# Softmax maxima in one pass, and layer 0's out-projection streamed between the heads

### What is the reference?

```python
# layer 0: 8 latent-attention heads (A) and 8 band-attention heads (B, with a bias by relative position)
h = h + concat(heads(A), heads(B)) @ ev_w_out          # 1024 x 1024
h = h + swiglu(rmsnorm(h), gate, up, down)             # hidden 2752
# layer 1: 8 differential heads, each with two softmaxes
a = softmax(q0 k0) - lam * softmax(q1 k1);  o = rmsnorm(a @ v)
h = h + concat(o) @ od_w_out
h = h + top-2-of-8 expert swiglu(rmsnorm(h))           # hidden 3584
```

### What was edited?

Scores: the pass that scales and adds the mask or bias and the two maxima behind it become one `tensor_tensor_reduce` for each of the two column ranges, which writes the negated sum and its minimum; the exponential takes scale -1. Layer 0: in MLA heads VectorE copies the transposed probabilities instead of ScalarE; each head's output is normed by itself; each pair of heads (a chunk of 128 columns) is transposed, copied and split between later heads, and six of the eight chunks are multiplied by the out-projection there, half a chunk in each pass from pass 10 on, where the unread products stood. This takes PSUM banks: from unit 8 on the scores have one bank, from head 4 on the transposed probabilities and the outputs have one each. Layer 1: two unread products a pass instead of three, and the low parts of two out-projection units at other places.

```diff
+        CHUNK_BANK = 1
+        ALONE_SCORES, ALONE_P = 8, 4
         DIFF_LAG, TURN_LAG, VALUE_LAG = 2, 3, 5
+        CHUNK_TURN, CHUNK_USE = VALUE_LAG + 2, VALUE_LAG + 4
+        STREAMED = DC - 2
...
         def score_bank(unit):
-            return SCORE_BANKS[unit % len(SCORE_BANKS)]
-        def output_bank(layer, n):
-            per, width = (2, 2 * C_DH) if layer else (4, A_V)
-            return 4 + n // per % 2, [t * per * width + n % per * width for t in range(TT)]
+            if unit < 16:
+                return unit % 2 if unit < ALONE_SCORES else 0
+            return SCORE_BANKS[unit % 16 % len(SCORE_BANKS)]
+        def score_before(unit):
+            if unit < 16:
+                return unit - (2 if unit <= ALONE_SCORES else 1)
+            return unit - len(SCORE_BANKS)
+        def p_bank(head):
+            return 2 if ALONE_P <= head < 16 else 2 + head % 2
+        def p_before(head):
+            return head - (1 if ALONE_P < head <= 16 else 2)
+        def output_bank(n):
+            return 4 + n // 2 % 2, [t * 4 * C_DH + n % 2 * 2 * C_DH for t in range(TT)]
+        def head_output(n):
+            bank = 4 + n % 3 if n < ALONE_P else 3
+            return ps[:, bank, 0:TT * A_V].rearrange("p (t d) -> p t d", t=TT)
+        def chunk(x, c):
+            return x[:, c, :].rearrange("p (t n) -> p t n", t=TT)
...
                 act.wait_ge(max_ready, unit + 1)
-                act.activation(s[:, slot, 0:P], s[:, slot, 0:P], ACT.Exp,
+                act.activation(s[:, slot, 0:P], s[:, slot, 0:P], ACT.Exp, scale=-1.0,
                                bias=negmax[:, u, 0:1], accum_out=psum_l[:, u, 0:1])
-                act.activation(s[:, slot, P:384], s[:, slot, P:384], ACT.Exp,
+                act.activation(s[:, slot, P:384], s[:, slot, P:384], ACT.Exp, scale=-1.0,
                                bias=negmax[:, u, 1:2], accum_out=psum_l[:, u, 1:2]).then_inc(exp_done, 1)
...
+            def turn_chunk(c):
+                act.wait_ge(chunk_psum, c + 1)
+                act.activation(chunk(xT_hi, c), turned_chunk, ACT.Copy).then_inc(chunk_hi, 1)
...
+            for i in range(heads + CHUNK_TURN):
                 if i in (4, 7, 10):
                     split_to(out0 + i // 3)
-                if i < A_HEADS + B_HEADS:
+                if i < heads:
                     exponentials(i, i, s0, i % S0)
-                if i >= TURN_LAG:
+                if A_HEADS + TURN_LAG <= i < heads + TURN_LAG:
                     turn_p(i - TURN_LAG, pt0)
-            turn_y(0, 0)
-            turn_y(0, 1)
+                if i > CHUNK_TURN and (i - CHUNK_TURN) % 2:
+                    turn_chunk((i - CHUNK_TURN) // 2)
+                if i == heads:
+                    split_to(out0 + 4)
...
                     dve.wait_ge(p_psum, slot_head + 1)
-                for a, n, rows in added:
-                    ins = dve.scalar_tensor_tensor(out=s[:, slot, a:a + n], in0=ps[:, score_bank(unit % 16), a:a + n], scalar=factor,
-                                                   in1=rows, op0=ALU.mult, op1=ALU.add)
-                ins.then_inc(scores_read, 1)
-                dve.wait_ge(scores_read, unit + 1)
-                dve.tensor_reduce(negmax[:, u, 0:1], s[:, slot, 0:P], AX.X, ALU.max, negate=True)
-                dve.tensor_reduce(negmax[:, u, 1:2], s[:, slot, P:384], AX.X, ALU.max, negate=True).then_inc(max_ready, 1)
-            def low_y(layer, half):
+                for t, (a, n) in enumerate(((0, P), (P, T))):
+                    ins = dve.tensor_tensor_reduce(out=s[:, slot, a:a + n], in0=ps[:, score_bank(unit), a:a + n], in1=added[t],
+                                                   scale=-factor, scalar=3e38, op0=ALU.add, op1=ALU.min, accum_out=negmax[:, u, t:t + 1])
+                ins.then_inc(max_ready, 1)
...
+            def turn_p(head, pt):
+                dve.wait_ge(p_psum, head + 1)
+                if head >= 2:
+                    dve.wait_ge(pv_done, head - 1)
+                dve.tensor_copy(pt[:, head % 2, :], ps[:, p_bank(head), 0:384]).then_inc(p_turned_mla, 1)
...
+            def low_chunk(c):
+                dve.wait_ge(chunk_hi, c + 1)
+                dve.tensor_tensor(chunk(xT_lo, c), turned_chunk, chunk(xT_hi, c).bitcast(F32), ALU.subtract).then_inc(chunk_ready, 1)
...
+            def head_normed(n):
+                dve.wait_ge(pv_done, n + 1)
+                dve.tensor_tensor(xs[:, :, n * A_V:(n + 1) * A_V], head_output(n),
+                                  rinv[:, n, :].unsqueeze(2).to_broadcast([P, TT, A_V]), ALU.mult).then_inc(head_out, 1)
...
+            for u in range(heads + CHUNK_TURN + 1):
                 if u in (6, 9, 12):
                     split_to(out0 + u // 3 - 1)
-                if u < A_HEADS:
-                    added, factor = [(0, 384, mask[:, :])], A_QK ** -0.5
+                if u % 4 == VALUE_LAG % 4 and VALUE_LAG <= u < heads + VALUE_LAG:
+                    head_reciprocals((u - VALUE_LAG) // 4)
+                if VALUE_LAG < u <= heads + VALUE_LAG:
+                    head_normed(u - VALUE_LAG - 1)
+                if u >= heads:
+                    added = None
+                elif u < A_HEADS:
+                    added, factor = (mask[:, 0:P], mask[:, P:384]), A_QK ** -0.5
                 else:
                     row = bias[:, u - A_HEADS, :]
-                    added, factor = [(0, P, row[:, P:T]), (P, T, row)], B_DH ** -0.5
-                scores(u, u, s0, u % S0, factor, added, u - S0 if u >= S0 else None)
-                if u in (10, 14):
-                    head_outputs(0, (u - 10) // 4)
-            for g in (2, 3):
-                head_outputs(0, g)
-            low_y(0, 0)
-            low_y(0, 1)
+                    added, factor = (row[:, P:T], row), B_DH ** -0.5
+                if u < heads:
+                    scores(u, u, s0, u % S0, factor, added, u - S0 if u >= S0 else None)
+                if TURN_LAG <= u < A_HEADS + TURN_LAG:
+                    turn_p(u - TURN_LAG, pt0)
+                if u > CHUNK_TURN + 1 and (u - CHUNK_TURN) % 2 == 0:
+                    low_chunk((u - CHUNK_TURN) // 2 - 1)
+                if u == heads + 1:
+                    split_to(out0 + 4)
             split_to(WIDE_FROM + 1)
...
-                if i >= C_HEADS - 1:
-                    split_to(AT["out1", 0, 0] + i - C_HEADS + 2)
+                if i == C_HEADS // 2:
+                    split_to(AT["out1", 0, 0] + 2)
...
-            low_y(1, 0)
+                head_outputs(g)
+            low_y(0)
+            split_to(AT["out1", 0, 0] + 3)
             output_norm(1)
-            low_y(1, 1)
+            low_y(1)
...
             def scores(unit, q, k):
-                if unit % 16 >= len(SCORE_BANKS):
-                    pe.wait_ge(scores_read, unit - len(SCORE_BANKS) + 1)
-                b = score_bank(unit % 16)
+                if score_before(unit) >= 0:
+                    pe.wait_ge(max_ready, score_before(unit) + 1)
+                b = score_bank(unit)
                 pe.matmul(ps[:, b, 0:P], q(0), k(P), start=True, stop=True)
                 pe.matmul(ps[:, b, P:384], q(1), k(T), start=True, stop=True).then_inc(scores_psum, 1)
-            def keep_busy(count):
+            def keep_busy(count, x):
                 for n in range(count):
-                    pe.matmul(ps[:, 7, :], xT_hi[:, n, 0:P], xT_hi[:, 0:2, :].rearrange("p c n -> p (c n)"), start=True, stop=True)
+                    pe.matmul(ps[:, 7, :], x[:, n, 0:P], x[:, 0:2, :].rearrange("p c n -> p (c n)"), start=True, stop=True)
+            def wait_turned(head):
+                if head < A_HEADS:
+                    pe.wait_ge(p_turned_mla, head + 1)
+                else:
+                    pe.wait_ge(p_turned, head - A_HEADS + 1)
...
-                    pe.wait_ge(p_turned, head - 1)
+                    wait_turned(p_before(head))
...
+            def turn_chunk(c):
+                pe.wait_ge(head_out, 2 * c + 2)
+                if c:
+                    pe.wait_ge(chunk_ready, c)
+                else:
+                    pe.wait_ge(max_ready, ALONE_SCORES)
+                for t in range(TT):
+                    ins = pe.transpose(turned_chunk[:, t, :], xs[:, t, c * P:(c + 1) * P], ident[:, :])
+                ins.then_inc(chunk_psum, 1)
+            def chunk_products(layer, c, tiles):
+                pe.wait_ge(chunk_ready, c + 1)
+                if c == 0:
+                    pe.wait_ge(head_out, ALONE_P)
+                hi, lo = split(AT[f"out{layer}", 0, c // 2])
+                for t in tiles:
+                    for nn in range(2):
+                        tok, col = slice(t * P, (t + 1) * P), slice(nn * N, (nn + 1) * N)
+                        ins = product(ps[:, 4 + TT * t + nn, :], xT_hi[:, c, tok], xT_lo[:, c, tok], hi[:, c % 2, col], lo[:, c % 2, col],
+                                      c == 0, False)
+                if c % 2 and t == TT - 1:
```

(140 more changed lines are left out.)

1 line of the change is left out of this document (removed).

### What does the profiler show before the change?

One profiled execution on the slowest core, in us unless ns is written; L12 is line 12 of the kernel. 1 busy time (PEld: TensorE's weight loads), 2 busy tenths in 40 slices (PEclk: granted clock), 3 DMA queues, 4 the chain that ended last, 5 costly groups with the idle time before them and its releaser, 6 DMA issues.

```text
span 1476.9 us, 17986 instructions
## 1 busy us (share of the span) xinstructions
PE 1427.5 (97%) x6705; PEld 1177.5 (80%) x6705; DVE 1177.6 (80%) x1003; ACT 959.4 (65%) x835; POOL 8.4 (1%) x49
## 2 busy tenths in 40 slices
PE   7899999999979899999999999999999999999998
PEld 6778788887757788888888888878888888888886
DVE  5984545446895799899898899879888988888986
ACT  5574533344564677777777777767776776777774
POOL 2000000000000000000000000000000000000000
PEclk9999999999999899999999999999999999999999
DMA  8404755375403599999999999989999999999993
GB/s 276 155 30 154 245 183 187 115 233 173 171 27 103 189 388 364 367 368 376 335 353 379 370 347 376 377 294 366 376 365 358 372 375 309 373 377 355 369 377 113
DMA packets 181604, 421.56 MB, mean 285 GB/s; under 512 B 9240, under 2 KB 12364, under 8 KB 181516
## 3 DMA queue, kind: packets, MB, share of 16 engines
q1 hardware_dynamic: 178460, 418.56, 79.1%
q0 software_dynamic: 560, 1.59, 0.4%
q10 hardware_dynamic: 2496, 0.23, 0.1%
HBM read 419.28 MB, written 1.06 MB: 285 GB/s over the span
## 4 chain that ended last, share of the span: by engine, by line
PE 83%; DVE 10%; ACT 3%; issue 3%; DMA 1%; ACTq 0%; DVEq 0%
PE ps L1672 25%; PE ps L1674 25%; PE ps L1673 25%; DVE w_lo L1027 2%; PE ps L2037 2%; DVE w_lo L1430 2%; ACT w_hi L641 1%; PE ps L2003 1%; DVE h L1559 1%; DVE work L1136 1%; PE ps L1772 1%; ACT w_hi L878 1%; PE ps L1779 0%; PE ps L2015 0%; PE ps L2014 0%
## 5 line engine op out<-in xcount | busy, mean ns | idle before, releaser
L1430 DVE TENSOR_TENSOR w_lo<-raw,w_hi 128x2048 fp32r<-128x2048 f32 x336 | 768.1, 2289 | 107.9 <-ACT w_hi L878 107.2
L878 ACT ACTIVATE w_hi<-raw 128x2048 fp32r<-128x2048 f32 x336 | 644.8, 1919 | 244.7 <-PE ps L1674 244.6
L1672 PE MATMUL ps<-w_hi,xT_hi 128*128 128x512 f32 (+2 forms) x1312 | 515.6, 393 | 14.8 <-issue 4.1
L1674 PE MATMUL ps<-w_hi,xT_lo 128*128 128x512 f32 (+2 forms) x1312 | 508.5, 388 | 0.0
L1673 PE MATMUL ps<-w_lo,xT_hi 128*128 128x512 f32 (+2 forms) x1312 | 507.4, 387 | 0.0
L1672 PEld LDWEIGHTS ps<-w_hi,xT_hi 128*128 128x128 f32 x1312 | 247.3, 189 | 67.9 <-issue 8.8
L1674 PEld LDWEIGHTS ps<-w_hi,xT_lo 128*128 128x128 f32 x1312 | 247.1, 188 | 51.0
L1673 PEld LDWEIGHTS ps<-w_lo,xT_hi 128*128 128x128 f32 x1312 | 247.6, 189 | 47.3
L1672 PE MATMUL ps<-w_hi,hT_hi 128*128 128x512 f32 (+1 forms) x548 | 214.7, 392 | 2.4 <-DVE hT_lo L1041 2.4
L1027 DVE TENSOR_TENSOR w_lo<-raw,w_hi 128x2048 fp32r<-128x2048 f32 (+4 forms) x65 | 138.3, 2137 | 98.1 <-ACT w_hi L641 97.9
L1674 PE MATMUL ps<-w_hi,hT_lo 128*128 128x512 f32 (+1 forms) x548 | 213.0, 389 | 0.0
(11 more groups left out here) (264 smaller groups left out, 717.0 us busy)
## 6 DMA issues: line engine op xcount, KB each, us to landing
raw<-in_od_ex_gate_dram SPq DMA_DIRECT2D x112, 1024.0 KB, 5.8
raw<-in_od_ex_up_dram SPq DMA_DIRECT2D x112, 1024.0 KB, 6.3
raw<-in_od_ex_down_dram SPq DMA_DIRECT2D x112, 1024.0 KB, 6.1
raw<-in_od_w_qkv_dram SPq DMA_DIRECT2D x12, 1024.0 KB, 5.2
raw<-in_ev_ff_gate_dram SPq DMA_DIRECT2D x10, 1024.0 KB, 5.2
raw<-in_ev_ff_up_dram SPq DMA_DIRECT2D x10, 1024.0 KB, 6.0
raw<-in_ev_ff_down_dram SPq DMA_DIRECT2D x10, 1024.0 KB, 5.0
raw<-in_ev_w_in_dram SPq DMA_DIRECT2D x5, 1024.0 KB, 8.8
```

The costliest lines, as they stand in the source:

```text
L878: act.activation(w_hi[:, (DENSE + q) % SPLIT, :], raw[:, r, :], ACT.Copy).then_inc(hi_ready, 1)
L1430: dve.tensor_tensor(w_lo[:, k, :], raw[:, raw_of(DENSE + q), :], w_hi[:, k, :].bitcast(F32), ALU.subtract).then_inc(lo_ready, 1)
L1672: pe.matmul(out, x_hi, hi, start=start, stop=False)
L1674: return pe.matmul(out, x_lo, hi, start=False, stop=stop)
```

### What were the times without the change?

| what | us |
|---|---|
| median of 3 runs (1477.2 to 1478.73) | 1477.59 |
| profiled execution, its own time | 1479.04 |
| its span in the profile | 1476.9 |
| TensorE busy | 1427.5 (97%) |
| VectorE busy | 1177.6 (80%) |
| ScalarE busy | 959.4 (65%) |

### Faster or slower?

The edit saved 0.67% of the run time.

The changed kernel took 1468.33 us (median of 4 runs, 1466.55 to 1469.82) against 1478.16 us for the kernel before on the same chip: a ratio of 0.9933, 95% interval 0.9916 to 0.995, or 9.8 us less. The profiled execution took 1468.48 us, its span is 1466.4 us.

A forecast was written before the change was run, and what follows sets the result against it. Layer 0's attention was taken as TensorE-bound, layer 1's as VectorE-bound; about 4.5 us less in layer 0 and 6.5 in layer 1 gave 1466.5 us, between 1460 and 1473 (faster 0.90).

The forecast's parts named there:

- Layer 1's maxima: Layer 1's heads, VectorE-bound: one pass in two pieces 0.75 us, 0.35 less for each of 16 units, 5.6 us, 4.5 arriving.
- Layer 1's moved subtraction: Layer 1: one 2.20 us weight subtraction goes behind the first half's outputs, where TensorE has products to run: 2 us gained.
- the step that failed: Layer 0's head loop: elsewhere than behind the last scores, a streamed pass of about 3.4 us outlasts VectorE's and ScalarE's work.
- 5.1 and 0.9 us gained and 1.8 us lost: Layer 0: 22 unread products fewer, 5.1 us; 2.2 us chain shrinking to 1.3; three transpose waits costing 1.8; about 4.5 less.
- The waits for the single bank of the transposed probabilities: Layer 0, three passes behind the last scores: transposes wait for the previous pass's copy, about 0.6 us each, 1.8 us lost.
- The chain ahead of the last unit: Layer 0, last head to out-projection: 2.2 us shrinks to a turn-copy-subtract chain of an estimated 1.3 us.
- The rival: Layer 0: single banks make TensorE wait about 1 us in 15 streamed passes, lower clock follows, about 1482 us; slower 0.04.

### Why was the prediction right in sum and wrong in its parts?

The main cause of the 9.8 us is the one-pass maximum in layer 1: put alone into the kernel before, it took 8.5 us off (1469.39 against 1477.92 us). With all of layer 1's part it was 9.6 us (1468.22 against 1477.8), and the whole change was 0.3 us faster than that. The forecast was 1466.5 us, 11 us less, of which 6.5 from layer 1 and 4.5 from layer 0: the sum was near and the split was not. That the two misses nearly cancelled was luck.

**Layer 1's maxima: right mechanism, size too small.** The forecast said that VectorE bounds layer 1's heads, priced a unit's one pass at 0.75 us, an estimate for which it had no row, and let 4.5 us of the saving arrive. A unit (the scores of one softmax) took 0.20 + 0.34 us on the chain of waits, against 0.47 + 0.29 + 0.33 us for sum and two maxima: the reduction comes with the pass. That is 0.55 us less for each of 16 units, 8.8 us of VectorE. With the one pass alone in the kernel before, the stretch from layer 1's first scores to the first squares of the head outputs shrank by 6.9 us, from 34.0 to 27.1. An estimated 1.7 us of this came through TensorE's clock: before, behind a 2.0 us wait for VectorE, TensorE spent 3.8 us of the chain at a granted clock of 0.50 (1.2 of 2.4 GHz), and with the one pass alone the clock was 1.00 in all of these heads. The forecast's sum had no such term.

The Trainium skill, "VectorE: DVE Perf Modes", under "Rules for kernel authors", calls `tensor_reduce` the slowest VectorE operation and says to consider restructuring. Restructuring paid here, but the trace does not show a reduction slower than its rival: over 256 columns it took 0.41 us and the fused pass 0.42, over 128 columns both 0.29. The saving is that one pass does what took two.

**Layer 1's moved subtraction: near the forecast, but not separated.** One weight subtraction, put where TensorE has products to run, was to give 2 us. With two subtractions moved and one unread product fewer per pass, the stretch to the squares went from 27.1 to 25.5 us and the time from 1469.39 to 1468.22 us; the two were measured at different times, and their runs overlap. What each of the two edits gave was not tested. One subtraction now runs beside the first out-projection products, off the chain. The other went into pass 4 of the head loop, where TensorE's longest wait is now 2.6 us; behind it TensorE ran 3.0 us at a granted clock of 0.50, and the transposes there take 0.90 us in place of 0.55.

**Layer 0: the step that failed.** The forecast said that, the three passes behind the last scores apart, a streamed pass (one that holds out-projection products) is longer than what VectorE and ScalarE must do in it. In the streamed passes that held: from pass 11 on they take 3.33 to 3.56 us (the forecast had 3.4), without a wait, up to the last scores. It was not asked of passes 5 to 9, which are not yet streamed and take 2.1 to 2.6 us of TensorE. There VectorE has taken on the copy of the probabilities (0.55 us), the norm of each head (0.28 us) and, in two passes, a 2.28 us weight subtraction, all in one queue. The copy waits until TensorE has weighed the values at the end of its pass; behind it come the subtraction, the norm, and only then the next scores. From unit 8 on the scores have one PSUM bank, so in this kernel a semaphore holds TensorE's next scores until these are read. It waited 1.3 us ahead of pass 10, and then pass 10 ran at a mean granted clock of 0.67, its out-projection products at 0.43 us each, the lower level of 1.2 GHz, in place of 0.23 at 2.4 GHz: 5.16 us in place of 3.55.

That the subtractions are needed for this is shown by leaving out the three of them: the wait and the low clock went, and layer 0's stretch, from its first scores to the norm behind the out-projection, became 59.6 us, 3.3 us under the changed kernel (1.7 ahead of pass 10, 1.6 in it) and 3.9 us under the kernel before. So most of the forecast's 4.5 us for layer 0 was there, and the subtractions in those passes took nearly all of it. (The forecast's own terms for layer 0, 5.1 and 0.9 us gained and 1.8 us lost, add up to 4.2.) Another place for them was not tried. Giving the copies back to ScalarE is no remedy: that kernel took 1471.95 us, since in ScalarE's queue a copy then stood behind a 1.90 us high part and two exponentials, TensorE waited 1.7 us for it, and pass 10 took 6.48 us at a granted clock of 0.51.

The part of the single bank is argued and not shown, since no run gave the banks back. In the kernel before, with three score banks, the subtraction of the same pass began at 93.73 us, the scores of head 9 were read from 95.93 us on, and TensorE began the next scores at 96.40 without a wait. After, behind the copy, it began at 95.33, those scores were read from 97.97 on, and the next began at 98.66. By these times the later start in the queue is much of the delay, and the three banks had little to hide before.

How much layer 0's part is worth in all is less sure than the 0.3 us: with layer 0's part alone the kernel was 2.6 us faster (1475.35 against 1477.92), though its profile shows layer 0's stretch at 66.1 us, longer than the 63.5 us before.

**Two terms of layer 0 that held.** The waits for the single bank of the transposed probabilities, behind the last scores, were put at 1.8 us for three and measured 2.0 us for three (0.5 to 0.7 us each). The chain ahead of the last unit was put at 1.3 us, an estimate without a row; TensorE waited 0.9 us there. The Trainium skill, "PSUM — Partial Sum Buffer", under "PSUM bank collisions raise a hardware error", says that a bank may not be read by one engine while another accesses the same partitions of it. In this kernel the semaphores keep transposes and copy apart, and must, since one head's probabilities overwrite the other's; what happens without that, no run here shows.

**The rival.** The forecast named waits of 1 us in each of 15 streamed passes with the lower clock behind them, and 1482 us. (The passes that hold its 72 products, six in each, are 12.) The kind was right, the extent was not: one wait of 1.3 us and one of 0.4, three of 0.5 to 0.7, and one pass at a low clock. Enough to use up most of layer 0's gain, not to turn the sum.

### What carries over to other kernels?

Where products are moved between passes, count each engine's queue pass by pass, with the rare large instruction in it: passes that hold on the mean fail where a 2.28 us weight subtraction stands ahead of the scores. Where fewer PSUM banks leave an engine less room to run ahead, choose the place of such an instruction anew along with the banks; that the banks alone would have sufficed was not tested. And price a fused reduction as little more than the elementwise pass it rides on (here 0.54 us on the chain against 0.47 for the pass alone), not as a pass plus a part of the old reduction.

### What did the runs show of the hardware that was not expected?

The same wait in the same code did not always cost the same. After the 1.3 us wait, pass 10 took 5.16, 5.14 and 6.50 us in three profiles with identical layer 0 code, at mean granted clocks of 0.67, 0.67 and 0.51, and in the third the pass after it was slow too; layer 0's stretch was 62.9, 62.9 and 66.1 us. The Trainium skill, "TensorE: Matmul & The Clock Gate", under "What's actually happening", says of a kernel's start that the number of products at the low clock varies from run to run of one kernel; these three show such a variation in the middle of one. In layer 1 the stretch from the squares to the next norm came out at 30.1 us in three profiles and at 28.5 to 28.6 us in five, in no evident order with the edits; where it took 30.1 us after, several of the first out-projection products took 0.43 us, and with layer 1's part alone, at 28.5 us, all but the first took 0.23. So a stage of one profile can be off by 1.5 to 3 us without any wait in it that differs, which is the size of what layer 0's part was to give.
